# Hybrid attention and mixture-of-experts layer: output projection's sums moved off the expert slots, three slot pairs loaded during it, order of the two expert arms swapped

**Trace summary.** The page is one execution under the profiler, slowest core; times in us unless marked ns, Lnnn a source line. Parts: engine busy times, 40 slices in busy tenths (PEclk is TensorE's granted clock), DMA queues, the critical chain, the costliest instruction groups (busy, mean ns, idle before and its releaser), DMA issues.

```text
span 1498.1 us, 22094 instructions
## 1 busy us (share of the span) xinstructions
PE 1461.7 (98%) x9188; PEld 926.1 (62%) x9188; DVE 566.3 (38%) x971; ACT 217.9 (15%) x439; POOL 46.4 (3%) x59
## 2 busy tenths in 40 slices
PE   7999999999999999999999998999999999999997
PEld 3444899898876574565565563755655655554443
DVE  7668777798643111112112122012012111121774
ACT  2110222300122101101101101011011011010310
POOL 0008300000000000000000000000000000000000
PEclk9999999999999999999999999999999999999999
DMA  9565334355439999999999999999999999999630
GB/s 366 175 211 201 149 142 143 140 197 225 166 118 409 427 427 428 430 428 429 428 429 428 428 428 426 427 427 427 428 428 429 428 428 428 427 426 423 255 140 28
DMA packets 44227, 499.22 MB, mean 333 GB/s; under 512 B 4840, under 2 KB 7048, under 8 KB 8840
## 3 DMA queue, kind: packets, MB, share of 16 engines
q1 hardware_dynamic: 41184, 492.85, 79.4%
q10 hardware_dynamic: 2984, 5.52, 1.4%
HBM read 494.68 MB, written 3.67 MB: 333 GB/s over the span
## 4 chain that ended last, share of the span: by engine, by line
PE 88%; DMA 9%; DVE 2%; issue 1%; ACT 0%; SPq 0%; ACTq 0%; DVEq 0%
PE ps L1789 24%; PE ps L1810 15%; PE ps L1545 10%; PE ps L1615 9%; PE ps L1743 8%; PE ps L1662 6%; PE ps L1882 6%; PE ps L1771 6%; DMA xa<-in_moe 4%; DMA ring<-in_moe 4%; PE ps L1727 1%; PE ps L1455 1%; DMA ring<-in_w_qkv 0%; PE ps L1799 0%; PE ps L1401 0%
## 5 line engine op out<-in xcount | busy, mean ns | idle before, releaser
L1789 PE MATMUL ps<-ring,xa 128*64 128x256 f32 x3584 | 395.2, 381 | 5.7 <-DMA ring<-in_moe 4.8
L1789 PEld LDWEIGHTS ps<-ring,xa 128*64 128x64 f32 x3584 | 258.8, 137 | 136.3 <-DMA ring<-in_moe 7.5
L1810 PE MATMUL ps<-ring,work 128*64 128x512 f32 x896 | 196.2, 594 | 1.5 <-DMA ring<-in_moe 1.0
L1299 DVE TENSOR_TENSOR h<-ps,h 128x512 f32<-128x512 f32 x128 | 88.5, 691 | 248.2 <-PE ps L1771 248.2
L1292 DVE TENSOR_TENSOR work<-ps,work 128x256 f32<-128x256 f32 x32 | 13.6, 424 | 429.1 <-PE ps L1789 429.1
L1810 PEld LDWEIGHTS ps<-ring,work 128*64 128x64 f32 x896 | 63.1, 137 | 122.4 <-issue 118.0
L1743 PE MATMUL ps<-work,xn 128*128 128x128 f32 x1024 | 120.9, 276 | 0.0
L1743 PEld LDWEIGHTS ps<-work,xn 128*128 128x128 f32 x1024 | 116.8, 192 | 6.2 <-issue 6.2
L1771 PE MATMUL ps<-bias,work 128*128 128x512 f32 x256 | 114.8, 599 | 0.0
L1615 PE MATMUL ps<-ring 128*128 128x128 f32 x768 | 95.2, 275 | 0.0
L1615 PEld LDWEIGHTS ps<-ring 128*128 128x128 f32 x768 | 90.4, 192 | 0.0
(11 more groups left out here) (261 smaller groups left out, 1159.8 us busy)
## 6 DMA issues: line engine op xcount, KB each, us to landing
ring<-in_moe SPq DMA_DIRECT2D x168, 2048.0 KB, 25.3
xa<-in_moe SPq DMA_DIRECT2D x24, 2048.0 KB, 28.0
ring<-in_w_qkv SPq DMA_DIRECT2D x24, 1024.0 KB, 7.8
ring<-in_w_bcu SPq DMA_DIRECT2D x24, 1024.0 KB, 4.8
ring<-in_wo SPq DMA_DIRECT2D x16, 1024.0 KB, 4.8
ring<-in_gate SPq DMA_DIRECT2D x16, 1024.0 KB, 18.9
xa<-in_xT SPq DMA_DIRECT2D x4, 512.0 KB, 8.7
h<-in_x SPq DMA_DIRECT2D x2, 1024.0 KB, 11.6
```

What stands on the lines that cost most here:

```text
L1299: nc.vector.tensor_tensor(hb, ps[:, (c + 2) % 4, :], hb, ALU.add).then_inc(s["add"], 1)
L1789: m = nc.tensor.matmul(ps[SLOTS * half:SLOTS * (half + 1), 2 + 2 * e + w, 0:SUB], xg[:, k, SLOTS * e:SLOTS * (e + 1)], rows[:, kk, SUB * h ...
L1810: m = nc.tensor.matmul(ps[SLOTS * e:SLOTS * (e + 1), 4 + c, :], hidT[:, e, k % 2, SLOTS * (k // 2):SLOTS * (k // 2 + 1)], rows[e][:, k, :] ...
```

**Starting point.**

| what | value |
|---|---|
| median of 3 runs | 1499.17 us (1498.98 to 1499.55) |
| profiled execution | 1499.78 us, span 1498.1 us |
| TensorE matmul busy | 1461.7 us, 98% |
| TensorE weight load busy | 926.1 us, 62% |
| VectorE busy | 566.3 us, 38% |
| ScalarE busy | 217.9 us, 15% |
| bytes moved by DMA | 499.22 MB, mean 333 GB/s |
| DMA on the chain that ended last | 9% |
| idle before the w1/w3 matmuls, mostly on DMA | 5.7 us |

**Reference program.**

```python
xn = rms_norm(h, g_mix)
q, k, v, gate_b, gate_c, u = split(xn @ w_in)
attn_out = diff_attention(q, k, v, ...)            # 8 heads, two softmaxes each
conv_out = short_gated_conv(gate_b, gate_c, u, conv_w, conv_b, g_conv)
                                                   # cu = c*u; causal width-3 conv; *b; group rms norm
h = h + concatenate([attn_out, conv_out]) @ w_o    # output projection, 2048x2048
hn = rms_norm(h, g_ffn)
for e in range(32):                                # top-1 group, top-2 experts in it
    hid = silu(hn @ w1[e]) * (hn @ w3[e])          # 2048 -> 512
    out = out + combine[:, e:e+1] * (hid @ w2[e])  # 512 -> 2048
h = h + out
gate = sigmoid(rms_norm(h, g_ple) @ w_ple_gate)
h = h + gate * (p @ w_ple_proj)
```

**Patch.** The sums of the output projection's weight parts go to `xn[:, 1]`, to `work` and to slot 5 (`w_t`), and its merges to `xn[:, 0]` (`w_u`), so that slots 12, 13, 8 and 9 are not used by it. SyncE loads slot pairs 10 and 12 after the last b, c, u block, and pair 8 once the four sums of z are done; before, only pair 10 came there, and 12 and 8 after the projection. The first tap of the convolution goes from VectorE to ScalarE (`conv_first`), the rest is spread over more steps, the first two norm sums of z move from step 14 to step 18 and to other PSUM banks, and `oz_sums` is called in plain order and partly later. `h_square` writes its unused squares to `route`. On TensorE the arm for no overflow is emitted first and the gate projection is emitted inside both arms.

```diff
--- before.py
+++ after.py
@@ -157,6 +157,9 @@
         oz_s = xa[:, (KT + HEADS) * S:].rearrange("p (j b s) -> p j b s", j=4, b=8)
         x_t = [ring[:, slot, :].rearrange("p (j n) -> p j n", j=4) for slot in (12, 13, 5)]
         g_t = [ring[:, slot, :].rearrange("p (a j n) -> p a j n", a=2, j=4) for slot in (12, 13, 5)]
+        w_t = [xn[:, 1, :].rearrange("p (a j n) -> p a j n", a=2, j=4),
+               work[:, 0:2048].rearrange("p (a j n) -> p a j n", a=2, j=4), g_t[2]]
+        w_u = xn[:, 0, :].rearrange("p (j n) -> p j n", j=4)
         x_u = ring[:, 9, :].rearrange("p (j n) -> p j n", j=4)
         x_s = ring[:, 10:12, :].rearrange("p a n -> p (a n)").rearrange("p (j b s) -> p j b s", j=4, b=8)
         v = ring[:, 6, :].rearrange("p (t n) -> p t n", t=T)
@@ -247,6 +250,7 @@
         s_o_n = sem("s_o_n")
         s_oT = sem("s_oT")
         s_cu = sem("s_cu")
+        s_tap = sem("s_tap")
         s_z_b = sem("s_z_b")
         s_zsq = sem("s_zsq")
         s_zsum = sem("s_zsum")
@@ -353,14 +357,14 @@
             i = X_UNITS + n
             unit = ring[:, i % DENSE_RING, :]
             first = unit.rearrange("p (a m) -> p a m", a=2)[:, :, 0:512].rearrange("p a (k n) -> p a k n", k=2)
-            return unit.rearrange("p (a k n) -> p a k n", a=2, k=2), g_t[(i + 2) % 3], first
+            return unit.rearrange("p (a k n) -> p a k n", a=2, k=2), (g_t if n < G_UNITS else w_t)[(i + 2) % 3], first
 
         def bank_ended(blk, p):
 
             return 7 * blk + min(ENDS.index(p) // 2 * 2 + 2, 7)
 
-        Z_BANKS = (4, 5, 6, 7)
-        OZ_ORDER = (4, 5, 0, 1, 2, 3, 6, 7)
+        Z_BANKS = (6, 7, 6, 7)
+        CONV_AT = (13, 14, 15, 16)
 
         def h_merged(w, n):
 
@@ -453,12 +457,14 @@
                 if i == X_UNITS + G_UNITS + DENSE_RING - 1:
                     sp.wait_ge(s_blk_p, 7 * len(G_BLOCKS))
                     load_moe(0, 10, moe_in)
-            for u in (0, 2, 4, 6, 12, 8, 14):
+                    load_moe(0, 12, moe_in)
+                if i == X_UNITS + G_UNITS + DENSE_RING + 2:
+                    sp.wait_ge(s_zsum, 4)
+                    load_moe(0, 8, moe_in)
+            for u in (0, 2, 4, 6, 14):
                 if u < DENSE_RING:
                     i = max(j for j in range(len(dense_units)) if j % DENSE_RING in (u, u + 1))
                     dense_used(sp, i)
-                elif u == 8:
-                    sp.wait_ge(s_blk_c, h_merged(3, 4))
                 elif u < RING_OWN:
                     sp.wait_ge(s_blk_p, 7 * len(G_BLOCKS + W_BLOCKS))
                 else:
@@ -620,7 +626,8 @@
                 else:
                     act.wait_ge(s_x_c, 12)
                 act.wait_ge(s_blk_p, bank_ended(blk, 1))
-                nc.scalar.activation(x_u[:, 0, 0:256], ps[:, g_bank(blk, 1), 0:256], ACT.Copy).then_inc(s_blk_p1, 1)
+                first = (x_u if blk < len(G_BLOCKS) else w_u)[:, 0, 0:256]
+                nc.scalar.activation(first, ps[:, g_bank(blk, 1), 0:256], ACT.Copy).then_inc(s_blk_p1, 1)
 
             def o_evac(u):
 
@@ -643,6 +650,13 @@
                 nc.scalar.activation(oT[:, 2 * m:2 * m + 2, :], ps[:, 6 + m % 2, :].rearrange("p (g s) -> p g s", g=2),
                                      ACT.Copy, scale=gsub[:, 0:1]).then_inc(s_oT, 1)
 
+            def conv_first(g):
+
+                act.wait_ge(s_cu, g // 4 + 1)
+                tap = R_CW + GROUPS * 2 + g
+                nc.scalar.activation(z[:, g, :], cu[:, g, :], ACT.Identity, bias=cols[:, R_CB + g:R_CB + g + 1],
+                                     scale=cols[:, tap:tap + 1]).then_inc(s_tap, 1)
+
             def z_square(m):
 
                 act.wait_ge(s_z_b, m + 1)
@@ -663,16 +677,15 @@
 
                 act.wait_ge(s_blk_c, h_merged(w, 3 + t))
                 act.wait_ge(s_sq, T + 2 * w + t)
-                nc.scalar.activation(work[:, 0:512], h[:, t, w * 512:(w + 1) * 512], ACT.Square,
+                nc.scalar.activation(route[:, 0:512], h[:, t, w * 512:(w + 1) * 512], ACT.Square,
                                      accum_out=hsq[:, t, w:w + 1]).then_inc(s_sq, 1)
 
             for m in range(UNITS + 2):
-                if m == 14:
+                if m in (13, 14):
+                    conv_first(2 * m - 26)
+                    conv_first(2 * m - 25)
+                if m == 16:
                     z_square(0)
-                    z_square(1)
-                if m == 15:
-                    z_root(0)
-                    z_root(1)
                 if m % 4 == 3:
                     g_first(m // 4)
                 if m >= 2:
@@ -694,8 +707,15 @@
                 act.dma_start(ple_w[k], a["w_ple_proj"][0, k * P:(k + 1) * P, :]).then_inc(ple_in[k], 16)
             act.wait_ge(s_o_ss, UNITS)
             nc.scalar.activation(o_rs[:], o_ss[:], ACT.Sqrt, bias=eps[:, 0:1], scale=1.0 / DV).then_inc(s_o_root, 1)
+            z_square(1)
+            z_root(0)
+            z_root(1)
             g_first(4)
+            conv_first(4)
+            conv_first(5)
             oT_evac(0)
+            conv_first(6)
+            conv_first(7)
             oT_evac(1)
             oT_evac(2)
             g_first(5)
@@ -1028,17 +1048,13 @@
                     rs = o_rs[:].rearrange("p (g t) -> p t g", t=T)[:, t, :].unsqueeze(2).to_broadcast([P, HEADS, DV])
                     nc.vector.tensor_tensor(o3, o3, rs, ALU.mult).then_inc(s_o_n, 1)
 
-            def conv(m):
-
-                dve.wait_ge(s_cu, m // 2 + 1)
-                for g in (2 * m, 2 * m + 1):
-                    def tap(w):
-                        return cols[:, R_CW + GROUPS * w + g:R_CW + GROUPS * w + g + 1]
-                    link(nc.vector.tensor_scalar(z[:, g, :], cu[:, g, :], tap(2), cols[:, R_CB + g:R_CB + g + 1],
-                                                 ALU.mult, ALU.add))
-                    for w, lag in ((1, 1), (0, 2)):
-                        link(nc.vector.scalar_tensor_tensor(z[:, g, lag:S], cu[:, g, 0:S - lag], tap(w), z[:, g, lag:S],
-                                                            ALU.mult, ALU.add))
+            def conv(g):
+
+                dve.wait_ge(s_tap, g + 1)
+                for w, lag in ((1, 1), (0, 2)):
+                    tap = cols[:, R_CW + GROUPS * w + g:R_CW + GROUPS * w + g + 1]
+                    link(nc.vector.scalar_tensor_tensor(z[:, g, lag:S], cu[:, g, 0:S - lag], tap, z[:, g, lag:S],
+                                                        ALU.mult, ALU.add))
 
             def conv_gate(m):
 
@@ -1067,7 +1083,7 @@
                 dve.wait_ge(*((s_oT, b + 1) if b < 4 else (s_z, b - 3)))
                 a11, a12 = ozT[:, 2 * b, 0:P], ozT[:, 2 * b + 1, 0:P]
                 a21, a22 = ozT[:, 2 * b, P:S], ozT[:, 2 * b + 1, P:S]
-                n = 4 * OZ_ORDER.index(b)
+                n = 4 * b
                 nc.vector.tensor_tensor(oz_s[:, 0, b, :], a21, a22, ALU.add).then_inc(s_oz_s, 1)
                 nc.vector.tensor_tensor(oz_s[:, 2, b, :], a11, a21, ALU.subtract).then_inc(s_oz_s, 1)
                 dve.wait_ge(s_oz_s, n + 1)
@@ -1083,33 +1099,32 @@
                 if u == OT_UNIT + 3:
                     conv_gate(2)
                     conv_gate(3)
-                    oz_sums(3)
+                    oz_sums(1)
                 g_right(u + 3)
                 if u < UNITS:
                     weights(u)
-                if u in (12, 13):
-                    conv(u - 12)
-                    conv_gate(u - 12)
-                if u in (16, 17):
-                    conv_norm(u - 16)
+                if u in CONV_AT:
+                    conv(CONV_AT.index(u))
+                if u == 14:
+                    conv_gate(0)
+                if u == 16:
+                    conv_gate(1)
                 if u == OT_UNIT - 2:
                     o_norm()
-                    oz_sums(4)
                 if u == OT_UNIT:
-                    conv(2)
-                    oz_sums(5)
+                    conv_norm(0)
                 if u == OT_UNIT + 1:
-                    conv(3)
+                    for g in range(4, 8):
+                        conv(g)
+                if u == OT_UNIT + 2:
+                    conv_norm(1)
                     oz_sums(0)
-                if u == OT_UNIT + 2:
-                    oz_sums(1)
-                    oz_sums(2)
 
             def h_merge(w):
 
                 blk = len(G_BLOCKS) + w
-                u = [x_u[:, j, 0:256] for j in range(4)]
-                uh = [x_u[:, j, 256:512] for j in range(4)]
+                u = [w_u[:, j, 0:256] for j in range(4)]
+                uh = [w_u[:, j, 256:512] for j in range(4)]
 
                 def product(p):
                     dve.wait_ge(s_blk_p, bank_ended(blk, p))
@@ -1133,13 +1148,17 @@
                 nc.vector.tensor_tensor(rows(0, 1), product(3), uh[2], ALU.add).then_inc(s_blk_c, 1)
                 nc.vector.tensor_tensor(rows(1, 0), uh[3], product(4), ALU.subtract).then_inc(s_blk_c, 1)
 
+            oz_sums(2)
```

(75 more changed lines are left out.)

**Forecast.** The prediction took the expert-load transfers, not TensorE, as the bound: about 1 us from early loads and 0 to 0.4 us from the arms, nothing elsewhere, so 1499.2 less about 1.2 is 1498.0 us, range 1495.6 to 1501.0 us.

**Effect.** New time over old: 0.9971, so close to no change.

| | before | after |
|---|---|---|
| median | 1499.2 us (8 runs, 1497.37 to 1500.76) | 1494.7 us (8 runs, 1493.71 to 1495.36) |
| ratio | | 0.9971, 95% interval 0.9962 to 0.9981 |
| span of the profiled execution | 1498.1 us | 1493.6 us |
| SyncE issues the load into the first freed slots | 473.74 us | 469.88 us |
| last expert load that TensorE waits for has landed | 1372.49 us | 1367.96 us |

The two last rows hold the whole difference. TensorE frees the first expert slots 3.9 us earlier, the stream of loads behind that point takes 898.1 us instead of 898.8 us, and the tail after the last awaited load takes 125.6 us in both.

A forecast was written before the change was run, and what follows sets the result against it.

The forecast's parts named there:

- The step that failed: Dense stages before the experts: the convolution and the sums lie under a busy TensorE and gain nothing.
- The stream of loads as the bound: Expert stage: transfers, not TensorE, set the end; DMA engines always busy between 556 and 900 us at 428 GB/s.
- The early loads: Pairs 12 and 8 preloaded: 9.8 us leaves the later burst, but the issue stays at 473.74 us; about 1 us gained.
- The arms: Middle of the experts: the swap ends TensorE's 5.64 us without a wait, later waited off; worth 0 to 0.4 us.
- The way to a slower time that was named: Projection's first block: TensorE waits for VectorE's late second activation sum, delaying the load stream, to 1502.5 us; slower 0.11.

The follow-up runs named there:

- the six kernels: Kernel before, arms alone, convolution's part alone, changed, changed with loads late, and before with squares moved; profiled spans 1498.1, 1496.7, 1493.7, 1493.6, 1493.5 and 1490.8 us.

**Why the prediction missed the gain.**

**The main cause.** The forecast was 1498.0 us, 1.2 us less than before. The change made the kernel 4.5 us faster, 1494.7 against 1499.2 us, because it removed one stall of TensorE in the attention steps that run beside the b, c, u blocks. ScalarE's queue held the square of a convolution result, which waited 5.7 us for VectorE, ahead of the evacuation that TensorE's next scores needed. TensorE stood 3.6 us; then its granted clock was 0.50, the level of 1.2 GHz, from 272 to 276 us, and it was back at 1.00 (2.4 GHz) only from 280 us on. With nothing but the two squares and the two sums that read them moved, in the kernel before, the whole stall was gone: the projection began 6.8 us earlier and the time was 1492.5 us. The changed kernel has those squares later too, and its b, c, u stage is 6.98 us shorter, but it gives 2.3 us back in the output projection. With the early loads and the swapped arms both undone, the changed kernel still took 1495.3 us.

**The step that failed** is the one that said that the convolution and the sums lie under a busy TensorE and gain nothing. It was put at nothing with no row behind it. TensorE looks busy there only by shares: in the profile's slices of 37 us, 3.6 us of idle time still reads as 9 tenths. The list of TensorE's waits shows the stall in one line, 3.6 us for ScalarE, with one occurrence. The low clock behind it is in no wait: of the 6.98 us, 3.58 us were idle, and a mean clock of 0.70 over 10 us, against 1.00 after the change, is some 3.0 us more.

**The stream of loads as the bound was right,** and it turns the missed stall into time one for one. Every kernel needed 898.1 to 898.8 us from the issue into the first freed slots to the last awaited landing. The forecast took the start of that stream as fixed, since TensorE would reach its experts no sooner; the dense stages set it. Over the six kernels that issue moved by 6.8 us, and the span by 7.3 us.

**The early loads worked as said, without their 1 us.** The change issues two 2 MB expert loads during the projection instead of after it. It was forecast that two more loads ahead of the first freed slots would only lengthen the idle time there, with about 1 us gained. With them put back behind the projection the kernel took 1494.9 us against 1494.7; from 465 to 470 us the DMA engines were 0.08 busy with the early loads and 0.90 without.

**The arms worked as said, at no gain that can be measured.** The arms are the two branches for the second half of the experts, and the one in use now comes first. 0 to 0.4 us were forecast for the end of TensorE's 5.6 us without a wait in the middle of the experts. With the arms alone swapped that stall vanished, the waits for loads grew from 6.9 to 13.2 us, and the time was 1498.9 against 1499.1 us, too small a difference to tell. The Trainium skill (Runtime: NRT & Kernel Launch, Instruction fetch mechanics) says that a taken branch to code outside the fetched window "forces a DMA fetch of the target page before execution can continue". The traces agree with it, since the stall was there, at 5.3 to 5.6 us, in the three kernels in which the arm in use stood second, and in none of the three others; no run here separates the fetch from other costs of the branch.

**The way to a slower time that was named was real, but its size was off and it came beside a larger gain.** The forecast said that VectorE would reach the second of the activation sums (sums of parts of the projection's input, which its products read) only after the last merge of the b, c, u blocks and the two gates of z, the convolution's result, and that TensorE would wait for it in the projection's first block; 1502.5 us was given, some 3 to 4 us. The changed kernel's timeline shows it:

```profile
327.73 3.34 DVE L1068 RECIPROCAL route<-route 128x512 f32<-128x512 f32 x1
...
331.11 0.88 DVE L1070 SCALAR_TENSOR_TENSOR ring<-ring,cols,route 128x256 f32<-128x256 f32 x2
...
335.65 1.29 DVE L1064 TENSOR_TENSOR ring<-ring 128x512 f32<-128x512 f32 x2
...
337.59 0.29 DVE L1092 TENSOR_TENSOR xa<-ring,xa 128x128 f32<-128x128 f32 x1
...
337.94 1.99 PE L1681 MATMUL ps<-ring,xa 128*128 128x256 f32 x8 [1.24 <-DVE xa L1092]
```

The first sum came late as well, at 332.9 us, behind the reciprocal of 3.34 us and the scaling of z behind it (0.88 us), with a wait of TensorE of 0.52 us. The last b, c, u block's merges stand behind that first sum: they begin 1.0 us after the projection's first product, and 2.4 us ahead of it in the kernel before. Together the two waits are 1.8 us, and the stretch from the projection to the first freed slots grew by 2.3 us. All of it is lost in the first block: from the projection's first product to its first norm sum it is 8.34 us here, and 6.05 us in the kernel before with the squares moved, which came out at 1492.5 us against 1494.7. That the new order of the activation sums and the reciprocal ahead of them cost this is read from the timelines; no run puts the old order back into the changed kernel.

The whole account: 7.0 us less in the b, c, u stage, which was missed; 2.3 us more in the projection, named only as a risk; 0.8 us more ahead of both and 0.7 us less in the stream, neither more than these two times differ by among the six kernels. Unrounded that makes the 4.5 us. Of the 1.2 us forecast for loads and arms, the runs show 0.2 us each, within their scatter.

**What to carry to other kernels.**

Before calling a stage full, read the list of waits of the engine that sets its pace, down to single occurrences, and compare the granted clock behind each; a busy share over tens of microseconds hid a stall of 3.6 us that cost some 6.6 us with the clock behind it. Where a fixed stream of transfers bounded the end, a stall of the compute engine beside it and more loads ahead of it were worth nothing that could be measured, while the microseconds ahead of its start counted in full. On an engine that takes its queue in order, place work that depends on a slow neighbour behind what the critical engine waits for.

**What the runs showed that was not expected.**

- A stop of 3.6 us cost nearly as much again in clock. In the kernel before the granted clock was 0.70 from 272 to 282 us, after a stop from 268.5 us; with the arms alone swapped the same stop of 3.6 us came with 0.83 in that window, and that execution freed its first slots 1.0 us earlier. So the same stall has no fixed price.
- VectorE's reciprocal of 128x512 float32 took 3.34 us, five times the 0.69 us of an addition of that size. In the changed kernel one stood right ahead of the first activation sum that the projection's first block needed.
